# Two experts' results instead of one kept in SBUF and added by table matmuls

## The diff under test

Expert 30's result stays in SBUF too. It gets a table of its own (in the buffer `extra`, free by then), made in the loop as expert 31's is: VectorE's picks at turns 14 and 16, the transposes on TensorE and the copies on ScalarE at turns 24 and 26. Its scatter is left out, and the reload waits for all scatters up to expert 29's. Behind the loop TensorE multiplies tables of both experts; the wait for the residual rows moves from ahead of all tables to ahead of tile 3's.

```diff
--- before.py
+++ after.py
@@ -26,6 +26,9 @@
 MAX_SPLIT = TOK // BLK - 1
 PAIRS = EXPERTS // 2
 PICKS_AT = 24
+
+STAYS = (EXPERTS - 2, EXPERTS - 1)
+TURNED_AT = {PICKS_AT: EXPERTS - 1, PICKS_AT + 2: EXPERTS - 2}
 EPS = 1e-6
 RING = 4
 NSLOT = 7
@@ -287,9 +290,12 @@
         sgate = arena_b[:, 9216:9728].rearrange("p (b n) -> p b n", b=2)
 
         hid = sgate
-        last_y = arena_b[:, 9728:10240]
-        pick_last = arena_b[:, 5376:5376 + NT * P].rearrange("p (t n) -> p t n", t=NT)
-        from_last = rt[:, 1440:1440 + NT * P].rearrange("p (t n) -> p t n", t=NT)
+        extra = sb("extra", [P, (KT + EXTRA_UP) * DE])
+        tiles_of = lambda r: r.rearrange("p (t n) -> p t n", t=NT)
+        last_y = {EXPERTS - 1: arena_b[:, 9728:10240], EXPERTS - 2: extra[:, NT * P:NT * P + SL]}
+        pick_last = {EXPERTS - 1: tiles_of(arena_b[:, 5376:5376 + NT * P]),
+                     EXPERTS - 2: tiles_of(extra[:, NT * P + SL:2 * NT * P + SL])}
+        from_last = {EXPERTS - 1: tiles_of(rt[:, 1440:1440 + NT * P]), EXPERTS - 2: tiles_of(extra[:, 0:NT * P])}
         hidT = arena_b[:, 3072:3328].rearrange("p (b c s) -> p b c s", b=2, c=2)
         ysb = arena_b[:, 8192:9216].rearrange("p (b n) -> p b n", b=2)
         tag_out = arena_b[:, 5376:5376 + 2 * NT * 2 * EXPERTS].rearrange("p (t j n) -> p t j n", t=NT, j=2)
@@ -304,7 +310,6 @@
         idx_ov = sb("idx_ov", [P, OVB // 2], I32)
         ov_tab = sb("ov_tab", [P, OVB + 1], I32)
 
-        extra = sb("extra", [P, (KT + EXTRA_UP) * DE])
         last_up = arena_b[:, 9728:10240].rearrange("p (k n) -> p k n", n=DE)
         extra_down = [arena_b[:, 3328:3328 + SL], arena_b[:, 3328 + SL:3328 + 2 * SL], arena_c[:, 2048:2560], arena_b[:, 5376:5376 + SL]]
         g_row = cs[:, 0:4, :].rearrange("p k n -> p (k n)")
@@ -701,7 +706,7 @@
             sp.dma_start(x[:, 4, :], kept_rows[:, 4, :]).then_inc(x1_back, 16)
 
             both_rows = y_rows.rearrange("(j t p) n -> t p j n", j=2, t=NT)
-            sp.wait_ge(y_out[0], 8 * EXPERTS)
+            sp.wait_ge(y_out[0], 8 * EXPERTS - 16)
             sp.wait_ge(y_out[1], 8 * EXPERTS - 16)
             for t in range(NT):
                 sp.dma_start(got[t], both_rows[t]).then_inc(got_in[t], 16)
@@ -719,7 +724,7 @@
                                         uv[ex].rearrange("e p k n -> (e p) k n"))
                         down_weights(ov_slot(j), dv[ex].rearrange("e p h n -> (e p) h n"))
 
-                sp.wait_ge(y_out[0], count * 32 + 8 * EXPERTS)
+                sp.wait_ge(y_out[0], count * 32 + (8 * EXPERTS - 16))
                 for t in range(NT):
                     sp.wait_ge(got_in[t], 16)
                     sp.dma_start(got[t], both_rows[t]).then_inc(got_in[t], 16)
@@ -873,7 +878,7 @@
                     continue
                 for p_ in range(2):
                     n = 2 * (m - 1) + p_
-                    if n < EXPERTS - 1:
+                    if n not in STAYS:
                         result_rows_out(n, p_, row_out[:, n:n + 1])
 
             pool.wait_ge(routed, 1)
@@ -1136,11 +1141,12 @@
                 silu(n, n % 2)
                 if n >= 1:
                     hidden_evacuate(n - 1, (n - 1) % 2)
-                if n == PICKS_AT:
-                    act.wait_ge(table_mm, 2)
+                if n in TURNED_AT:
+                    act.wait_ge(table_mm, 2 + (n - PICKS_AT) // 2)
                     act.wait_ge(routed, 1)
-                    act.activation(from_last[:, 0:3, :], bank[4][:, P:4 * P].rearrange("p (t n) -> p t n", t=3), ACT.Copy)
-                    act.activation(from_last[:, 3:NT, :], bank[5][:, P:3 * P].rearrange("p (t n) -> p t n", t=2),
+                    to = from_last[TURNED_AT[n]]
+                    act.activation(to[:, 0:3, :], bank[4][:, P:4 * P].rearrange("p (t n) -> p t n", t=3), ACT.Copy)
+                    act.activation(to[:, 3:NT, :], bank[5][:, P:3 * P].rearrange("p (t n) -> p t n", t=2),
                                    ACT.Copy).then_inc(last_ready, 1)
             hidden_evacuate(EXPERTS - 2, EXPERTS % 2)
             act.wait_ge(gfin_mm, 1)
@@ -1616,12 +1622,12 @@
                 pe.wait_ge(down_in[s], 16 * down_parts(s) * (len(in_slot_before(n)) + 1) + (16 if s == EXTRA else 0))
                 down(s, n % 2)
 
-            def picks_of_last():
-
-                pe.wait_ge(picked, 3)
+            def picks_of_last(n, turn):
+
+                pe.wait_ge(picked, 3 + turn)
                 for t in range(NT):
                     to = P * (1 + t % 3)
-                    last = pe.transpose(bank[4 + t // 3][:, to:to + P], pick_last[:, t, :], ident)
+                    last = pe.transpose(bank[4 + t // 3][:, to:to + P], pick_last[n][:, t, :], ident)
                 last.then_inc(table_mm, 1)
 
             def final_scale():
@@ -1649,8 +1655,8 @@
                 if n == 0:
                     out_table()
                 if 1 <= n < EXPERTS - 1:
-                    if n == PICKS_AT + 1:
-                        pe.wait_ge(last_ready, 1)
+                    if n - 1 in TURNED_AT:
+                        pe.wait_ge(last_ready, 1 + (n - 1 - PICKS_AT) // 2)
                     pe.wait_ge(hid_done, n)
                     hidden_T(1 - p_)
                 if n // 2 + 1 < PAIRS and n >= 1:
@@ -1658,8 +1664,8 @@
                     rows_T(pair, range(4 * p_, 4 * p_ + 4) if n > 1 else range(KT))
                 if 1 <= n < EXPERTS - 1:
                     finish(n - 1)
-                if n == PICKS_AT:
-                    picks_of_last()
+                if n in TURNED_AT:
+                    picks_of_last(TURNED_AT[n], (n - PICKS_AT) // 2)
             pe.wait_ge(hid_done, EXPERTS)
             hidden_T((EXPERTS - 1) % 2)
             finish(EXPERTS - 1)
@@ -1708,29 +1714,34 @@
                     if last_:
                         ins.then_inc(x2_mm, 1)
 
-            def last_rows(t, first, last_):
-
-                for half in range(2):
+            def last_rows(n, t, first, last_, halves=(0, 1)):
+
+                for half in halves:
                     part_ = slice(BLK * half, BLK * half + BLK)
-                    pe.matmul(sum_bank(t, half)[:, :], from_last[part_, t, :], last_y[part_, :], start=first, stop=last_)
-
+                    ins = pe.matmul(sum_bank(t, half)[:, :], from_last[n][part_, t, :], last_y[n][part_, :], start=first, stop=last_)
+                return ins
+
+            pe.wait_ge(last_ready, 2)
+            pe.wait_ge(y_ev, EXPERTS - 1)
+            for t in range(3):
+                last_rows(EXPERTS - 2, t, True, False)
+            pe.wait_ge(y_ev, EXPERTS)
+            for t in range(3):
+                last_rows(EXPERTS - 1, t, False, False)
             pe.wait_ge(x1_back, 16 * 2)
-            pe.wait_ge(last_ready, 1)
-            pe.wait_ge(y_ev, EXPERTS)
-            for t in range(4):
-                if t == PE_RESIDUAL:
-                    sum_rows(t, (x[:, t, :],), True, False)
-                last_rows(t, t != PE_RESIDUAL, False)
+            sum_rows(PE_RESIDUAL, (x[:, PE_RESIDUAL, :],), True, False)
+            for n in STAYS:
+                last_rows(n, PE_RESIDUAL, False, False)
             for t in range(3):
                 pe.wait_ge(x2_dve, t + 1)
                 sum_rows(t, (got[t][:, 0, :],), False, True)
             t = NT - 1
             pe.wait_ge(out_ready, 2)
             sum_rows(t, (x[:, t, :],), True, False)
-            part_ = slice(0, BLK)
-            pe.matmul(sum_bank(t, 0)[:, :], from_last[part_, t, :], last_y[part_, :], start=False, stop=False)
-            part_ = slice(BLK, 2 * BLK)
-            pe.matmul(sum_bank(t, 1)[:, :], from_last[part_, t, :], last_y[part_, :], start=False, stop=True).then_inc(x2_mm, 1)
+            for n in STAYS:
+                last_rows(n, t, False, False, (0,))
+            last_rows(EXPERTS - 2, t, False, False, (1,))
+            last_rows(EXPERTS - 1, t, False, True, (1,)).then_inc(x2_mm, 1)
             pe.wait_ge(x2_dve, 4)
             sum_rows(3, (got[3][:, 0, :],), False, True)
             pe.wait_ge(got_in[t], 16)
@@ -2202,22 +2213,22 @@
 
                 dve.wait_ge(down_mm, n + 1)
                 if n >= EXPERTS:
-                    dve.wait_ge(y_out[0], 8 * EXPERTS + 16 * (n - EXPERTS))
-                elif n >= 2 and n != EXPERTS - 1:
+                    dve.wait_ge(y_out[0], 8 * EXPERTS - 16 + 16 * (n - EXPERTS))
+                elif n >= 2 and n not in STAYS:
                     dve.wait_ge(y_out[p_], 16 * (n // 2))
-                to = last_y if n == EXPERTS - 1 else ysb[:, p_, :]
+                to = last_y[n] if n in STAYS else ysb[:, p_, :]
                 tt(to, bank[6 + p_][:, :], gate_row[:, p_, :], ALU.mult).then_inc(y_ev, 1)
 
-            def picks_of_last():
+            def picks_of_last(n):
 
                 for t in range(NT):
-                    last = dve.tensor_scalar(pick_last[:, t, :].rearrange("p (a s) -> p a s", a=2), row_over(hit(t, 0), 2),
```

(11 more changed lines are left out.)

## The computation

```python
def expert_step(acc, inp):
    w1e, w3e, w2e, ge = inp
    hid = jax.nn.silu(t @ w1e) * (t @ w3e)
    return acc + ge[:, None] * (hid @ w2e), None
acc, _ = lax.scan(expert_step, jnp.zeros_like(t), (w1, w3, w2, gates.T))
...
x = x + g2 * hier_moe(xn, ...)
y = rmsnorm(x, final_norm_g)
```

## Baseline

| what | value |
|---|---|
| time before, median of 3 | 656.14 us (654.13 to 656.92) |
| profiled execution, its own time | 655.16 us |
| profiled execution, its span | 652.7 us |
| PE, DVE, ACT, POOL busy | 91%, 50%, 24%, 24% of the span |
| mean granted TensorE clock | 0.983 |
| bytes moved by DMA over the span | 188.42 MB, mean 289 GB/s |

### Its profile

One profiled execution on the slowest core, in us unless ns is written; L12 is line 12 of the kernel. 1 busy time (PEld: TensorE's weight loads), 2 busy tenths in 40 slices (PEclk: granted clock), 3 DMA queues, 4 the chain that ended last, 5 costly groups with the idle time before them and its releaser, 6 DMA issues.

```text
span 652.7 us, 9020 instructions
## 1 busy us (share of the span) xinstructions
PE 595.6 (91%) x3679; PEld 424.8 (65%) x3679; DVE 323.7 (50%) x650; ACT 154.0 (24%) x298; POOL 154.7 (24%) x125
## 2 busy tenths in 40 slices
PE   3799999999999999999999798999999878887875
PEld 3569999988888876744788696555555434444421
DVE  1443117816070326736977864455456655254347
ACT  5234532113223213346221111101101000100123
POOL 0041642333432300013620111222212211111200
PEclk9989999999999999999999889999999998899999
DMA  7985640753303059987961989999999999999984
GB/s 268 386 320 194 219 162 1 264 193 124 113 17 130 0 176 372 382 296 273 340 215 75 390 316 381 416 419 417 420 418 415 421 419 414 422 419 416 402 346 175
DMA packets 53452, 188.42 MB, mean 289 GB/s; under 512 B 6000, under 2 KB 6184, under 8 KB 42272
## 3 DMA queue, kind: packets, MB, share of 16 engines
q1 hardware_dynamic: 45176, 166.33, 65.5%
q0 software_dynamic: 7264, 18.86, 7.7%
q10 hardware_dynamic: 968, 2.63, 1.1%
HBM read 172.28 MB, written 21.79 MB: 297 GB/s over the span
## 4 chain that ended last, share of the span: by engine, by line
PE 72%; DMA 16%; DVE 6%; SPq 2%; ACT 2%; issue 1%; DVEq 0%; POOLq 0%; ACTq 0%
DMA ring<-in_w_up_e 12%; PE bank L1227 12%; PE bank L1228 11%; PE bank L1229 11%; PE bank L1581 10%; PE bank L1601 5%; PE bank L1443 3%; PE bank L1186 3%; SPq L564 2%; PE bank L1203 2%; PE bank L1526 2%; PE bank L1573 2%; DMA arena_cd<-expert_in_rows,idx 1%; PE bank L1463 1%; PE bank L1281 1%; PE bank L1706 1%
## 5 line engine op out<-in xcount | busy, mean ns | idle before, releaser
L1581 PE MATMUL bank<-ring,arena_ab 128*64 128x256 f32 x336 | 78.1, 386 | 12.4 <-DMA ring<-in_w_up_e 12.0
L753 POOL TENSOR_TENSOR w_lo<-ring,w_hi 128x1024 fp32r<-128x1024 f32 x25 | 61.3, 2453 | 109.8 <-ACT w_hi L940 109.8
L1585 PE MATMUL bank<-ring,arena_ab 128*64 128x256 f32 x336 | 78.1, 386 | 0.0
L1581 PEld LDWEIGHTS bank<-ring,arena_ab 128*64 128x64 f32 x336 | 45.9, 139 | 45.7 <-DMA ring<-in_w_up_e 18.0
L1751 DVE TENSOR_TENSOR arena_ab<-arena_ab,bank 64x256 f32<-64x256 f32 x32 | 19.4, 607 | 104.8 <-ACT arena_ab L1123 104.7
L1227 PE MATMUL bank<-arena_ab_r,w_hi 128*128 128x320 f32 x192 | 61.6, 321 | 3.7 <-DVE xn_lo L1751 3.6
L1227 PE MATMUL bank<-w_hi,arena_ab_r 128*128 128x512 f32 x160 | 63.3, 396 | 0.0
L1228 PE MATMUL bank<-w_lo,arena_ab_r 128*128 128x512 f32 x160 | 62.9, 393 | 0.0
L1229 PE MATMUL bank<-w_hi,xn_lo 128*128 128x512 f32 x160 | 62.8, 392 | 0.0
L861 POOL DMA_INDIRECT expert_out_rows<-arena_ab,row_out x31 | 31.5, 1016 | 129.7 <-DVE arena_ab L1751 123.9
L1228 PE MATMUL bank<-xn_lo,w_hi 128*128 128x320 f32 x192 | 59.4, 310 | 0.0
(11 more groups left out here) (319 smaller groups left out, 1111.6 us busy)
## 6 DMA issues: line engine op xcount, KB each, us to landing
ring<-in_w_ada SPq DMA_DIRECT2D x11, 2048.0 KB, 12.6
ring<-in_w_down_e SPq DMA_DIRECT2D x21, 1024.0 KB, 23.9
ring<-in_w_gate_e SPq DMA_DIRECT2D x21, 1024.0 KB, 21.0
ring<-in_w_up_e SPq DMA_DIRECT2D x21, 1024.0 KB, 23.9
ring<-in_w_in SPq DMA_DIRECT2D x6, 2048.0 KB, 8.4
arena_ab<-in_w_down_e SPq DMA_DIRECT2D x15, 512.0 KB, 24.8
expert_out_rows<-ring SPq DMA_DIRECT2D x1, 5120.0 KB, 21.8
x<-in_w_gate_e SPq DMA_DIRECT2D x5, 1024.0 KB, 25.9
```

Source lines behind the costliest of these rows:

```text
L753: pool.tensor_tensor(as_piece(w_lo[p_ % 2], p_), piece_of(w, p_), as_piece(w_hi[p_ % 2], p_), ALU.subtract).then_inc(w_lo_ready, 1)
L1581: pe.matmul(bank[2 + p_][0:BLK, 0:DE], lhs, w_gate(s)[:, kt, :], start=(kt == 0), stop=(kt == KT - 1))
L1585: last = pe.matmul(bank[2 + p_][BLK:2 * BLK, 0:DE], lhs, up_rows(s, kt), start=(kt == 0), stop=(kt == KT - 1))
```

## A guess before measuring

The prediction took the end to be bounded by the reload chain, then TensorE, ScalarE and VectorE in turn; 1.5 + 1.7, about 3.1 us slower, gave 659.1 us, range 655.8 to 661.3.

## Measured

Run time went up by 0.54%.

The changed kernel took 659.42 us (median of 6, 658.91 to 660.57) against 654.68 us of the kernel before in the same comparison. The ratio is 1.0054 with a 95% interval of 1.0031 to 1.0076: slower, by about half a per cent. The profiled execution has a span of 657.3 us (its own time is 659.12 us), 4.6 us above that of before.

The account below looks back on a forecast made before the run.

Parts of the forecast that it names:

- its two terms: End stage: a later first sum on TensorE, 1.5 us, plus the order of tile 4's table products, 1.7 us.
- The earlier reload doesn't reach the end: End stage: the reload's gain of 2.6 us stops short of the end, because TensorE gets more work there.
- The reload starts 2.6 us earlier: Reload behind the scatters: expert 29's lands at 619.8, so the reload can start about 2.6 us earlier.
- Four added pairs of table products delay the first sum by 1.3 to 1.8 us: TensorE ahead of its first sum: 3.4 us added, against 0.77 us idle and 0.9 to 1.3 us returned.
- the price of the branch between the loop and the sums: TensorE after its last expert matmul: passing its branch, for which ScalarE shows 0.93 us.
- The order of tile 4's products costs 1.7 us, three serial steps: Tile 4's table products on TensorE: both experts on each half in turn, about three serial steps, 1.7 us more.
- Nothing else changes on the path: Rest of the path: no further change, since the expert loop itself is bounded by weight transfers.

## Looking back

### Why the prediction was right, and what it missed

The prediction was 659.1 us, and 659.42 us was measured, with a ratio of 1.0054 (1.0031 to 1.0076). That the two lie 0.3 us apart is partly luck: the forecast added 3.0 us to a kernel before of 656.14 us (its two terms add up to 3.2), and the comparison found 4.74 us on one of 654.68 us (659.42 - 654.68) and a second one, with 12 executions of the changed kernel, 3.75 us on one of 655.36 us. The main cause of the slowdown is that the added table products (the matmuls that add expert 30's kept result to the rows of the tokens) make TensorE the bound of the end stage (from the start of the last down projection to the end of the span). Without expert 30's products, and so without its result, the kernel took 655.62 us, level with the kernel before (ratio 0.9997, 0.9970 to 1.0024), and its stage was 3.3 us shorter than the changed kernel's. Of the 3.3 us by which the stage grew from before to after, about half is TensorE's clock, which the prediction did not have; two of its own terms were too large by nearly the same amount. The two counts go together: the products cost 3.3 us, the earlier start of the tables and the earlier reload gave 1.7 us back, and the clock took 1.7 us.

- **"The earlier reload doesn't reach the end."** Right. VectorE's first row sum began 1.78 us earlier, counted from the last down projection, but TensorE's first sum, its first matmul over reloaded rows, began 0.80 us later. With the reload held back by 2.33 us the first sum did not move (11.05 us against 11.06).
- **"The reload starts 2.6 us earlier."** Between the two profiles of the changed kernel: counted from the last down projection it was issued 1.54 us earlier in one (0.29 us ahead of it instead of 1.25 us behind it) and 3.07 us in the other (1.82 us ahead). From the issue of expert 29's scatter to that of the reload it took 8.16 us (613.93 to 622.09) and 6.63 us (613.58 to 620.21), where 7.12 had been assumed. As the gain doesn't reach the end, the miss had no price.
- **"Four added pairs of table products delay the first sum by 1.3 to 1.8 us."** Right in its direction, mis-sized: 0.80 us. The pairs cost 3.36 us (9.18 us from the first product to the first sum, 5.82 us of work before) as forecast. What was wrong is the price of the branch between the loop and the sums: 0.93 us of idle time that ScalarE shows was taken over to TensorE, but TensorE's first table product followed its last expert matmul without a gap, so that the whole 1.79 us of the former wait for the residual came back, and with it the 0.77 us that the first sum had waited for VectorE. 3.36 - 1.79 - 0.77 = 0.80.
- **"The order of tile 4's products costs 1.7 us, three serial steps."** Wrong in its mechanism: it cost 0.86 us. With both experts on one half first in the code, the two pairs took 1.92 us, as much as tile 3's two pairs in the other order (1.06 us before, for one pair). The trace has expert 30's two halves from 646.04 and expert 31's two from 647.00, so there were two steps and not three.
- **"Nothing else changes on the path."** Wrong, by 1.70 us. The first two sums, which both found their rows ready, ran as one block and left TensorE idle for 3.58 us ahead of the third (2.90 us before). The clock then fell to half for a stretch (granted 0.68 over it, 1.00 before), and the third sum with tile 4's residual took 5.40 us instead of 3.70. Filling the pause with matmuls that add zeros left 0.89 us of it, kept the clock at 1.00 and took 2.3 us off the median and 1.7 us off the stage. That it was the longer pause that made the clock fall is not shown: it fell behind 2.94 us too, in the kernel without expert 30's products, and of the kernel before only one execution has a profile.

So the sum of 3.1 us met the measured 3.3 us of the stage by luck: 0.7 and 0.8 us too much in two terms stood against 1.7 us that were missing. The rest of the difference between the two profiled spans, 1.27 us, lies ahead of the last down projection, and 1.02 us of it ahead of the expert loop.

### What to carry to other kernels

Work that moves from a DMA to an engine has to be counted against the idle time of that engine in that stage: here 3.36 us of added products met 2.56 us of idle time, and the earlier reload behind them was worth nothing. An engine that gets its data earlier can also finish a block earlier and pause longer; look at what the clock does behind each pause, and put work that is already possible there rather than behind it (a later tile's residual, when its bank is free, would be such work; it was not tried). Compare a stage from an instruction that both kernels have, not from the start of the span, when the stages ahead of it vary by more than the effect.

### What the runs showed of the hardware

- Ahead of the third row sum, TensorE's clock fell from 2.4 to 1.2 GHz behind pauses of 3.58 us (two profiles of two) and 2.94 us (one), and did not behind pauses of 0.89, 2.90 and 3.10 us (one profile each). 2.94 lies between 2.90 and 3.10, so in these five kernels the length of the pause alone did not decide it; each time the clock fell it cost 1.70 us here. The Trainium skill, "TensorE: Matmul & The Clock Gate", section "Part 1: The HAM clock gate", says that the hardware's activity window runs freely and does not start with the kernel, so that the moment at which the clock rises varies from run to run. If the same holds for its fall, 2.94 us may drop it and 3.10 us keep it; the traces fit that, and no run here shows it.
- The reload's issue and its landing are loosely tied: issued 1.82 us ahead of the last down projection, 0.29 us ahead of it and 2.04 us behind it, VectorE's first row sum, which waits for it, began 6.02, 6.00 and 7.10 us behind that start. What held the two early ones was not tried.
- The two products of a tile that read the lower and the upper 64 partitions run side by side: in the kernel before, tile 4's two started at 642.34 and 642.35 us and the pair took 1.06 us. The Trainium skill, "TensorE: Matmul & The Clock Gate", section "Part 3: Packing small matmuls", describes matmuls in different row groups of the array as overlapping; the trace agrees.
